# The one-hot pairs of tile 1 made by ScalarE with absolute difference and rectifier, not by VectorE

## What was changed

VectorE makes no pairs for tile 1 any more; ScalarE does, a batch ahead of its copy of the batch before. Where VectorE compared (equal gives 1), ScalarE takes |id - index| and then max(0, 1 - that), in place, with drains between dependent steps; the left matrix is then scaled by the weight in a third step. VectorE's dot products are no longer cut into batches. The pairs of tile 2 stay with VectorE.

```diff
@@ -2369,15 +2369,38 @@
                 nc.scalar.copy(spread2[:, :, k:k + BATCH], ps_g[:, m % BANKS, :].rearrange("p (t i) -> p i t", t=BATCH)
                                ).then_inc(outer_saved, 1)
 
+            def one_hot(pairs, a, k):
+                for b in range(BATCH):
+                    nc.scalar.activation(pairs[:, b, :], ids[:, :], ACT.Abs, scale=-1.0, bias=turned_ids[:, a, k + b:k + b + 1])
+                act.drain()
+                return nc.scalar.activation(pairs, pairs, ACT.Relu, scale=-1.0, bias=n.ones[:, 0:1])
+
+            def make_pairs(m):
+                k = m * BATCH
+                if m >= 2:
+                    act.wait_ge(outer_done, m - 1)
+                one_hot(right[:, m % 2, :, :], 0, k)
+                one_hot(left[:, m % 2, :, :], 1, k)
+                act.drain()
+                for b in range(BATCH):
+                    pair = left[:, m % 2, b, :]
+                    last = nc.scalar.activation(pair, pair, ACT.Copy, scale=turned_ids[:, 2, k + b:k + b + 1])
+                last.then_inc(pair_made, 1)
+                if m:
+                    save_outer(m - 1)
+
             save_ids(0)
+            act.drain()
+            act.wait_ge(ids_loaded, 16)
             exp_gate(0, P)
             act.wait_ge(scored, 3)
             nc.scalar.copy(sample_scores[0:NS], ps_s[0:NS]).then_inc(sample_saved, 1)
-            for m in range(2 * PER_PIECE):
-                save_outer(m)
+            for m in range(3 * PER_PIECE):
+                make_pairs(m)
             exp_gate(1, P)
-            for m in range(2 * PER_PIECE, BATCHES):
-                save_outer(m)
+            for m in range(3 * PER_PIECE, BATCHES):
+                make_pairs(m)
+            save_outer(BATCHES - 1)
             act.wait_ge(dotted, 1)
             nc.scalar.activation(dots[:, 0, :], dots[:, 0, :], ACT.Gelu).then_inc(gelued, 1)
             save_ids(1)
@@ -2433,15 +2456,11 @@
                 G.bg(remaining * (piece + 1) // PIECES - remaining * piece // PIECES)
             nc.vector.tensor_copy(ij[:, :, :], router.e01[:, :, :])
             dve.drain()
-            dve.wait_ge(ids_loaded, 16)
-            dve.wait_ge(ids_saved, 1)
-            step = PICKS // BATCHES
+            step = PICKS // PIECES
             for piece in range(PIECES):
                 route(1, piece, P, s0, eid[:, 1, :])
-                for m in range(piece * PER_PIECE, (piece + 1) * PER_PIECE):
-                    make_pairs(m)
-                    for pick in plan.u[2][m * step:(m + 1) * step]:
-                        dot(pick)
+                for pick in plan.u[2][piece * step:(piece + 1) * step]:
+                    dot(pick)
             dve.drain().then_inc(dotted, 1)
             ahead, rest = plan.u[3][:3], plan.u[3][3:]
             dot(ahead[0])
```

## The program it belongs to

```python
def block(hb):                                   # a tile of 128 tokens
    ...
    eid = jnp.take_along_axis(cid, sel, axis=-1)   # expert = i * 128 + j
    g = jax.nn.softmax(sc, axis=-1)
    u = p['peer_u'][eid]
    act = jax.nn.gelu(jnp.einsum('nd,nhkd->nhk', hb, u), approximate=False)
    w = (g * act.astype(jnp.float32)).astype(hb.dtype)
    return jnp.einsum('nhk,nhkd->nd', w, p['peer_v'][eid])
```

## Where the time went without the edit

| what | value |
|---|---|
| time, median of 3 runs | 5334.22 us (5327.73 to 5336.80) |
| the profiled execution: its time / its span | 5324.71 us / 5322.9 us |
| VectorE busy | 2695.0 us, 51% of the span |
| ScalarE busy | 375.1 us, 7% |
| TensorE busy | 4070.1 us, 76% |
| GpSimd busy | 1300.6 us, 24% |
| moved by DMA | 1411 MB, mean 265 GB/s |

### Its profile

The page is one execution under the profiler, slowest core; times in us unless marked ns, Lnnn a source line. Parts: engine busy times, 40 slices in busy tenths (PEclk is TensorE's granted clock), DMA queues, the critical chain, the costliest instruction groups (busy, mean ns, idle before and its releaser), DMA issues. The chain is left out here.

```text
span 5322.9 us, 42261 instructions
## 1 busy us (share of the span) xinstructions
PE 4070.1 (76%) x16480; PEld 3081.5 (58%) x16480; DVE 2695.0 (51%) x3937; ACT 375.1 (7%) x881; POOL 1300.6 (24%) x790
## 2 busy tenths in 40 slices
PE   7789987999988879855669478978111399999962
PEld 6778864888877767744567467767111344444420
DVE  1120133211017966655536763661999866665567
ACT  1010000100001000001200010001000100000000
POOL 0000000000000334331135732530265322222246
PEclk9899977999998969876659776989555699999986
DMA  4434442343545989883369986993597789999999
GB/s 144 149 119 144 129 127 62 103 150 127 174 138 191 334 294 387 333 328 125 145 252 360 411 342 274 364 387 103 208 367 293 319 360 419 403 407 420 420 418 375
DMA packets 386137, 1411.42 MB, mean 265 GB/s; under 512 B 41906, under 2 KB 94626, under 8 KB 264098
## 3 DMA queue, kind: packets, MB, share of 16 engines
q0 software_dynamic: 113184, 824.23, 38.3%
q1 hardware_dynamic: 239362, 561.30, 29.4%
q10 hardware_dynamic: 33392, 23.19, 1.4%
HBM read 1381.10 MB, written 31.70 MB: 265 GB/s over the span
## 5 line engine op out<-in xcount | busy, mean ns | idle before, releaser
L2053 POOL DMA_INDIRECT ring<-in_peer_u,eid x256 | 476.3, 1861 | 2534.3 <-DVE gate L2139 1692.6
L1898 PE MATMUL m_psg<-hT,W 128*128 128x256 f32 (+1 forms) x3072 | 691.0, 388 | 28.1 <-DVEq L154 19.0
L2058 DVE SCALAR_TENSOR_TENSOR ring<-ring,h 128x2048 f32<-128x2048 f32 x256 | 578.4, 2287 | 212.6 <-DMA ring<-in_peer_u,ex_eid 211.9
L1898 PEld LDWEIGHTS m_psg<-hT,W 128*128 128x128 f32 x3072 | 591.1, 193 | 125.3 <-DVEq L154 21.2
L2058 DVE SCALAR_TENSOR_TENSOR ring<-ring,hx 128x2048 f32<-128x2048 f32 x256 | 578.2, 2288 | 102.0 <-DMA ring<-in_peer_u,eid 73.9
L2053 POOL DMA_INDIRECT ring<-in_peer_u,ex_eid x256 | 386.1, 1508 | 822.5 <-DVE ring L2058 561.5
L2063 DVE SCALAR_TENSOR_TENSOR ex_s<-ring,ex_dots,ex_s 128x2048 f32<-128x2048 f32 x128 | 301.0, 2352 | 163.0 <-DMA ring<-in_peer_v,ex_eid 156.5
L2319 PE MATMUL ex_ps<-ex_right,ex_left 128*128 128x128 f32 x512 | 105.3, 370 | 351.2 <-DVE ex_left L2423 350.9
L470 PE MATMUL pr_ps<-hT,W 128*128 128x256 f32 (+1 forms) x1536 | 342.7, 386 | 3.9 <-DVEq L154 3.9
L2063 DVE SCALAR_TENSOR_TENSOR hx<-ring,dots,hx 128x2048 f32<-128x2048 f32 x128 | 300.8, 2350 | 65.4 <-DMA ring<-in_peer_v,eid 59.0
L470 PEld LDWEIGHTS pr_ps<-hT,W 128*128 128x128 f32 x1536 | 294.8, 192 | 50.3 <-DVEq L154 4.2
(11 more groups left out here) (516 smaller groups left out, 5426.3 us busy)
## 6 DMA issues: line engine op xcount, KB each, us to landing
W<-in_w_in SPq DMA_DIRECT2D x200, 1024.0 KB, 5.3
W<-in_w_branch SPq DMA_DIRECT2D x48, 1024.0 KB, 9.3
W<-in_w_out SPq DMA_DIRECT2D x32, 1024.0 KB, 5.1
ex_v<-in_peer_v SPq DMA_DIRECT2D x32, 1024.0 KB, 10.7
hx<-in_peer_v SPq DMA_DIRECT2D x32, 1024.0 KB, 9.5
qT<-in_peer_v SPq DMA_DIRECT2D x32, 1024.0 KB, 9.1
h<-in_peer_v SPq DMA_DIRECT2D x32, 1024.0 KB, 9.5
W<-in_w_mem_kv SPq DMA_DIRECT2D x16, 1024.0 KB, 5.1
```

Of the source, the lines that this page charges most:

```text
L1898: last = nc.tensor.matmul(out[:, b, 0:C], n.W.slot(unit)[:, k, b * P:(b + 1) * P], rows[:, k0 + k, 0:C], start=(first and k == 0), stop=(f ...
L2053: nc.gpsimd.indirect_dma_start(pick.row, None, table, bass.IndirectOffsetOnAxis(ids, 0)).then_inc(pick.landed[0], 16)
L2058: nc.vector.scalar_tensor_tensor(pick.row, pick.row, 1.0, h, ALU.mult, ALU.mult, accum_out=out).then_inc(pick.used[0], 1)
```

## Forecast, written ahead of the run

The prediction took VectorE to pace tile 2's dot phase at 10.48 us a batch, gathers close behind. Relief, moved store and removed waits summed to 27 - 20 + 16 = 23 us less: 5311 us, range 5293 to 5328.

## Measured

New time over old: 0.9972, so close to no change.

The changed kernel takes 5316.16 us (5306.17 to 5326.04, 10 runs), the kernel before 5329.56 us in the same comparison (5320.36 to 5336.80, 10 runs): a ratio of 0.9972, 95% interval 0.9961 to 0.9982, or 13 us less. The profiled execution took 5306.17 us, its span is 5304.4 us.

What follows compares the result with a forecast made beforehand.

Steps and rivals of the forecast that it cites:

- Gathers alone reach 422 GB/s, so a batch of four cannot fall below 9.94 us, and of 52 us about 27 can be won: Dot phase of tile 2: four gathered rows need at least 9.94 us against 10.48 us a batch, so about 27 us gained.
- five that wait in the ring: Start of each of the dot phase's four pieces: five rows already waiting, where VectorE runs at its own 2.21 us.
- ScalarE needs some 6.5 us a batch and ends long before VectorE: ScalarE's pairs and copy: 5.5 us a batch, with drains some 6.5, 210 us in all, ending near 4050 us.
- The way to a slower kernel: ScalarE's batch rises to 13 us through table switches or drains: about 5370 us; slower by over 0.2% given 0.08.
- The store costs about 20 us in the dot phase: Store of the spread, moved into the dot phase: its 8.4 MB cost about 20 us at 422 GB/s, less any routing-gap share.
- About 16 us of waiting at the end of the phase go with the store: End of dot phase: ScalarE's 18.0 us and most of VectorE's 22.8 us waits go; about 16 us on the path.
- ScalarE's 18.0 us wait for the store: End of dot phase: ScalarE's wait for the 32.8 us store, claimed to go once the store leaves there.
- An earlier start is kept to the end: Behind the dot phase: the kernel streams at a full DMA share, so an earlier start is kept to the end.

## Afterwards

### Why the prediction came out nearly right, and which step was off

**The main cause.** VectorE gives up 52 us of pairs (1.63 us in each of 32 batches), and the kernel gets 13 us, because the gathers behind it were already close to the most that the DMA engines gave (400 of 422 GB/s), and because the store of tile 1's matrix now runs among them. Measured from the opening of the dot phase to the streamed matmul, the sum is: 26.6 us won by VectorE's relief (the changed kernel against the one before, the 8.4 MB store cut to 0.5 MB in both), 7.7 us won as the store leaves the end of the phase (what cutting it is worth in the kernel before), 18.7 us lost as it now lies among the gathers (what cutting it is worth in the changed kernel): 26.6 + 7.7 - 18.7 = 15.6 us. The three terms come from the same four traces, so that they add up is no test of them; the medians of whole runs give 25.5, 8.9 and 20.8 us. The other half of VectorE's relief goes to the bytes of the gathers: with 4 KB instead of 8 KB per row and the store cut, in both kernels, the same relief is worth 47.4 us (5263.1 against 5309.4 us in the whole time), so the bytes of whole rows swallow about 21 us.

**"Gathers alone reach 422 GB/s, so a batch of four cannot fall below 9.94 us, and of 52 us about 27 can be won"**: the limit is right, and the 26.6 us meet the number in part by luck. In the dot phase, where the prediction had all of it, the relief is worth 21.8 us with the store cut in both kernels; 4.5 us more came behind the phase, between the Gelu and tile 2's pairs, where this term put nothing. The prediction's own figures lead there too: of the 32 rows of a piece, five that wait in the ring at 2.21 us and 27 at 2.49 make 78.3 us, against 83.8 for eight batches of 10.48, or 22 us in four pieces, not 27. A piece of 32 dot products fell from 84.0 to 78.4 us, with the steady rows 2.48 us apart. The chain of waits of the changed kernel runs through GpSimd's issue of gathers, 2.18 + 0.30 us a row, and could be read as an issue limit; with 4 KB rows, as many gathers and as many issues, the piece took 70.8 us, VectorE's own pace, so the limit is the bytes.

**"ScalarE needs some 6.5 us a batch and ends long before VectorE"**: right, 5.75 us; the store was issued at 4037.76 us, forecast near 4050. An activation with a per-partition operand takes 0.39 us, not 0.31, but four in a row overlap to 1.26 us. The way to a slower kernel, table switches between absolute difference, rectifier and copy, did not occur: the trace has 28 table loads before and 28 after. The Trainium skill, "ScalarE: Activation LUTs", section "Table sets: the hidden batching unit", says that relu, copy and abs are in every table set, and this trace agrees.

**"The store costs about 20 us in the dot phase"**, into which ScalarE's early end moves it: right, 18.7 us by cutting it out of the changed kernel; the piece that it lies in took 98.1 us and 80.3 without it. None of it fell into a routing gap.

**"About 16 us of waiting at the end of the phase go with the store"**: this is the step that was off, by most in the sum. The wait between Gelu and pairs did shrink by 13.3 us, but the kernel before with its store cut gained only 7.7 us, so not all of this goes with the store. Two things were overvalued. ScalarE's 18.0 us wait for the store was worth nothing: from tile 2's first pair to the streamed matmul it is 55.3 us before and 55.4 us in the changed kernel, since VectorE's 32 batches of 1.63 us set that stretch and ScalarE, at 0.59 us a copy, catches up. And of VectorE's 15.7 us of waits for gathers 7.2 us remained without the store, with other loads issued at the same time. So the sum, forecast as 27 - 20 + 16 = 23 us less, came out as 26.6 - 18.7 + 7.7 = 15.6 us less at the streamed matmul and 13 us in the time. By place it is 7 us forecast and 2.4 measured in the dot phase, and 16 forecast and 13.3 measured behind it.

**The time.** 5316.16 us is 5 us above the forecast and inside its range of 5293 to 5328, but the gain is little more than half of the forecast one: 0.28% (0.18 to 0.39) against 23 of 5334 us, or 0.43%. The forecast started from 5334.22 us, the median of three runs; over ten the kernel before takes 5329.56 us. These 5 us hide half of the gain's miss, and that was luck.

**"An earlier start is kept to the end"**: right, 15.6 us at the streamed matmul and 14.3 us at the end of the span.

**Left open.** Putting the store back to the end in the changed kernel leaves 18.6 us of gain (ratio 0.9968, 0.9958 to 0.9977, against 0.9972, 0.9961 to 0.9982, with the early store; the intervals overlap), so where it lies matters little there: it costs 16.4 us late and 18.7 us early. Why the same place costs only 7.7 us in the kernel before is shown in part: without the store, the end from Gelu to pairs takes 13.0 us there and 8.5 us in the changed kernel, where tile 3's residual rows are loaded earlier, in the dot phase; that this load makes the difference is likely, but no run moved it alone. The remaining 4 us lie in the dot phase itself and weren't traced further. A gain from spreading the store over stretches in which the gathers pause wasn't tried.

### What to carry to other kernels

Before moving work off the engine that paces a loop, find the second limit behind it and its distance: here 400 GB/s were in use and 422 GB/s the most that gathers had shown elsewhere in the same trace, so only some 5% of each steady batch could be won however much work left VectorE; a piece fell by 6.7%, since its first rows had been waiting in the ring. Look at what the moved work lets start earlier: a transfer that comes forward into a stretch that is now bound by DMA costs its bytes there, 18.7 us here. And a long wait of an engine that catches up within the next stretch, such as 18 us on ScalarE, is no gain on the path.

### What the runs showed of the hardware

An issue of a gather on GpSimd takes 0.94 us while VectorE waits (during the store) and 2.18 us while VectorE works through dot products. With the pause of 0.30 us behind it, it keeps step with them: 2.48 us with whole rows, 2.21 us with half rows (1.91 us an issue in the steady part). The Trainium skill, "SBUF — State Buffer", section "SBUF: two separate sides", describes a port pair that GpSimd and VectorE hold in turn and that can hold up descriptors written by GpSimd; the two durations agree with it, and no run here isolates the mechanism. It didn't set the pace: with half rows the issue was still about twice as long as during the store, and VectorE's idle time before the 32 dot products of a piece was 0.1 us.

While the store and the gathers ran together, the DMA engines moved 429 GB/s, as against 422 GB/s with gathers alone, but dot products started only every 7.31 us instead of 2.48. From one row of 1.05 MB in that time, an estimate gives the gathers 143 GB/s, a third of the rate, and the store's four transfers two thirds.
